# Memory projection inside the sampled softmax, norms inside the projections, and cross attention head by head

**Trace summary.** The page is one execution under the profiler, slowest core; times in us unless marked ns, Lnnn a source line. Parts: engine busy times, 40 slices in busy tenths (PEclk is TensorE's granted clock), DMA queues, the critical chain, the costliest instruction groups (busy, mean ns, idle before and its releaser), DMA issues. The chain is left out here.

```text
span 3254.3 us, 48589 instructions
## 1 busy us (share of the span) xinstructions
PE 2901.0 (89%) x19586; PEld 2249.2 (69%) x19586; DVE 832.8 (26%) x2609; ACT 322.5 (10%) x842; POOL 504.8 (16%) x558
## 2 busy tenths in 40 slices
PE   6999988879999836988889999999999999986776
PEld 5886877766544313865778999999888888853223
DVE  1114665547200020012113363200111111123222
ACT  1011100015200000001001211110000000000000
POOL 0000000000000000000000000011333333347775
PEclk9999998858699967999799999999999999989888
DMA  4443420015066358405134877898999999999998
GB/s 173 154 143 117 144 124 1 14 44 182 1 194 193 124 177 303 147 0 220 62 133 179 294 276 274 294 368 330 414 414 414 414 415 414 409 365 406 409 407 325
DMA packets 171037, 770.57 MB, mean 237 GB/s; under 512 B 20577, under 2 KB 39650, under 8 KB 124802
## 3 DMA queue, kind: packets, MB, share of 16 engines
q1 hardware_dynamic: 85874, 479.97, 39.7%
q0 software_dynamic: 76944, 281.05, 21.8%
q10 hardware_dynamic: 8064, 7.34, 0.7%
HBM read 758.81 MB, written 17.85 MB: 239 GB/s over the span
## 5 line engine op out<-in xcount | busy, mean ns | idle before, releaser
L1885 POOL DMA_INDIRECT zone<-in_peer_v,rows x528 | 494.9, 937 | 1498.0 <-DVE rows L2142 880.4
L1925 PEld LDWEIGHTS ps<-xT,ring 128*128 128x128 f32 x4096 | 483.2, 190 | 54.4 <-issue 54.4
L1925 PE MATMUL ps<-xT,ring 128*128 128x136 f32 x4096 | 503.9, 281 | 0.0
L1898 PE MATMUL ps<-xT,ring 128*128 128x128 f32 x4096 | 458.9, 275 | 1.1 <-DMA ring<-in_peer_u 1.1
L1898 PEld LDWEIGHTS ps<-xT,ring 128*128 128x128 f32 x4096 | 457.9, 192 | 1.8 <-DMA ring<-in_peer_u 1.3
L1965 PE MATMUL ps<-zone,W 128*32 128x512 f32 x2112 | 291.8, 676 | 67.1 <-DMA zone<-in_peer_v,rows 66.8
L1319 PE MATMUL ps<-pages,uT 128*128 128x512 f32 x512 | 227.4, 600 | 0.8 <-PEq L1125 0.8
L1965 PEld LDWEIGHTS ps<-zone,W 128*32 128x32 f32 x2112 | 61.2, 117 | 221.6 <-issue 108.9
L473 PE MATMUL ps<-hT,ring_in 128*128 128x264 f32 x896 | 201.4, 388 | 10.1 <-PEq L196 10.1
L473 PEld LDWEIGHTS ps<-hT,ring_in 128*128 128x128 f32 x896 | 171.4, 191 | 40.1 <-issue 10.5
L2168 DVE TENSOR_SCALAR hot<-ps,con 128x512 f32<-128x512 f32 x66 | 49.6, 751 | 527.3 <-PE ps L1939 527.2
(11 more groups left out here) (453 smaller groups left out, 2670.5 us busy)
## 6 DMA issues: line engine op xcount, KB each, us to landing
ring<-in_peer_u SPq DMA_DIRECT2D x256, 1024.0 KB, 7.8
ring_in<-in_w_in SPq DMA_DIRECT2D x48, 1024.0 KB, 4.9
pages<-in_k_pages SPq DMA_DIRECT2D x128, 384.0 KB, 3.7
ring<-in_w_out SPq DMA_DIRECT2D x16, 1024.0 KB, 5.5
ring<-in_peer_wq SPq DMA_DIRECT2D x16, 1024.0 KB, 4.7
zone<-in_peer_v,rows POOLq DMA_INDIRECT x528
o_win<-in_win SPq DMA_DIRECT2D x2, 4088.0 KB
vpages<-in_slc_v ACTq DMA_DIRECT2D x56, 128.0 KB, 3.3
```

The source lines that it names most:

```text
L1885: pool.indirect_dma_start(out=bufs[u % BUFS][:, c, :], out_offset=None, in_=table, in_offset=bass.IndirectOffsetOnAxis(ap=rows[:, t:t + 1] ...
L1898: mm = pe.matmul(ps[:, k, 0:P], ring[:, k, c * P:(c + 1) * P], hf[:, c, 0:P], start=(c == 0), stop=(c == KC - 1))
L1925: mm = pe.matmul(ps[:, j % 2, 0:TB], ring[:, k, c * P:(c + 1) * P], hf[:, c, P:T], start=(c == 0), stop=(c == KC - 1))
```

**Starting point.**

- median of 3 runs: 3263.77 us
- profiled execution: 3255.93 us
- its span: 3254.3 us
- mean granted TensorE clock: 0.918
- PE busy: 2901.0 us (89%)
- DVE / ACT / POOL busy: 832.8 / 322.5 / 504.8 us
- HBM: 239 GB/s over the span

**Computes.**

```python
def hybrid_layer(x, mem_k, mem_v, ...):
    h = rmsnorm(x, norm_mix_g);  u = h @ w_in
    o_rw = rwkv7_mix(u[..., :RW_COLS], ...)
    o_nsa = rmsnorm(nsa_attend(q, gates, kc, vc, ks, vs, kw, vw, ...), nsa_norm_g)
    x = x + concat([o_rw, o_nsa]) @ w_out
    qx = (rmsnorm(x, norm_x_g) @ xq).reshape(B, S, 4, 128) * 128 ** -0.5
    pa = softmax(einsum('bshd,bmhd->bhsm', qx, mem_k))
    x = x + einsum('bhsm,bmhd->bshd', pa, mem_v).reshape(B, S, 512) @ xo
    return x + peer_ffn(rmsnorm(x, norm_ffn_g), peer_wq, peer_sub_keys, peer_u, peer_v)

# prompt: the memory's keys and values are projected here, and are outputs too
mem_h = rmsnorm(mem_prompt, mem_norm_g)          # 256 x 2048
p_mem_k = mem_h @ xk;  p_mem_v = mem_h @ xv      # 256 x 512 each
# sampled tokens: keys and values of 256 memory tokens each come from a cache (4 MB each)
```

**Change tried.**

- **Window block and softmax block become one.** GpSimd loads the pages that ACT loaded (b = 1 and 3). The memory's norm and its first three key heads are computed in it: squares on ACT, sums on PE, and the DVE multiplies `mT` by the gain alone. The reciprocal root `rrm` is applied to the products instead. `xk` and `xv` are loaded in eight slices of 128 columns (1 MB, rows of 512 bytes) into two slots of `uT`, by SP (0 and 1) and ACT (2 to 7). `mT` is loaded in an earlier block.
- **Value block**: between its halves PE computes the fourth key head and the values in four column slices. Waits for pages are for a group of four pages of all sequences at once.
- **`out_project`** replaces `rms` "nsa", `project(w_out)`, `rms` "x" and `project(xq)`: the rwkv half of `cat` is multiplied in all four banks before the nsa half is scaled; squares of the next norm stand between tiles; `xg = x * gain` feeds `xq`, and the reciprocal root goes on its output.
- **`cross`** is one block from the scores to the experts' queries. It is pipelined by head; sampled scores and products are packed in four column groups; `xo`, residual store, norm and `peer_wq` follow. `mem_v` and `xo` are loaded at its start, `mem_k` in the block before. The first four `peer_u` tiles are loaded at its end.
- **`experts`**: HA and HB lie in two tensors, HB in pieces of 28 and 100 experts, so a pick of groups 32 to 65 takes two products a token.

```diff
 @@ value_pages, window and softmax block @@
-                @block.scalar
+                @block.gpsimd
+                def _(pool):
                     for m in range(4):
-                        value_pages(act, 1, m)
-                        value_pages(act, 3, m)
+                        value_pages(pool, 1, m, landed=s_vq[m])
+                        value_pages(pool, 3, m, landed=s_vq[m])
...
+    def mem_weights(eng, i):
+        src = d["xk"] if i < 4 else d["xv"]
+        eng.dma_start(slots[i % 2], src[:, :, (i % 4) * P:(i % 4 + 1) * P]).then_inc(s_tile[i % 2], 16)
...
 @@ value block, scalar @@
                         value_pages(act, VS + 1, m)
                         value_pages(act, VS + 3, m, 2, 2)
+                    for i in range(5, 8):
+                        act.wait_ge(s_mm, i - 1)
+                        mem_weights(act, i)
 @@ value block, tensor @@
+                        if half == 0:
+                            pe.wait_ge(s_tile[1], 32)
+                            for c in range(KC):
+                                km = pe.matmul(ps[:, 2, 0:TP], slots[1][:, c, :], mT[:, c, :], ...)
...
+                            for i in range(4, 8):
+                                pe.wait_ge(s_tile[i % 2], 16 * (i // 2 + 1))
+                                if i >= 5:
+                                    pe.wait_ge(s_out, i - 1)
+                                for m in range(2):
+                                    for c in range(KC):
+                                        km = pe.matmul(ps[:, 2 + (i + 1) % 2, m * P:(m + 1) * P],
+                                                       mT[:, c, m * P:(m + 1) * P], slots[i % 2][:, c, :], ...)
+                                km.then_inc(s_mm, 1)
 @@ out_project, tensor @@
+            for k in range(RING):
+                pe.wait_ge(landed[k], r0 * 16)
+                part(k, 0, range(8))
+            for k in range(RING):
+                part(k, 0, range(8, KC)).then_inc(used[k], 1)
+            for m in range(RING, KC):
+                part(k, i, range(KC)).then_inc(used[k], 1)
+                squares(m - 3)
 @@ cross, sync @@
+                sp.dma_start(cv, d["mem_v"]).then_inc(s_in, 16)
+                for c in range(4):
+                    sp.dma_start(wo[c], d["xo"][:, c, :]).then_inc(s_in, 16)
 @@ cross, tensor @@
+                for r in range(8):
+                    for a in range(4):
+                        n = 8 * a + r
+                        mm = pe.matmul(ps[32 * a:32 * a + 32, 4, 0:TP], Q[:, n * 32:(n + 1) * 32],
+                                       ck[:, n // 4, n % 4, :], ..., tile_position=(0, 32 * a))
...
+                pe.wait_ge(s_in, 80)
 @@ experts, pick @@
+                        for x, part in zip((0, SPLIT), HB):
+                            k = SPLIT if x == 0 else P - SPLIT
+                            mm = pe.matmul(ps[:, 3, c * P + x:c * P + x + k], hot[:, n % 2, c, :],
+                                           part[:, :, t - P], start=True, stop=True)
```

More of the change, by code:

```diff
@@ L315, in build @@
         credit(used + drained)
+        head = sb(top, "head", [P, HEAD])
         with ExitStack() as st:
[L317 to L335, removed]
@@ L354, in build @@
[L354 to L359 removed]
+            cat = head[:, 0:AT_UT].rearrange("p (c t) -> p c t", t=T)
+            uT = head[:, AT_UT:HEAD].rearrange("p (c t) -> p c t", t=T)
+            gate = sb(st, "gate", [P, 3])
+            ptab = sb(st, "ptab", [1, P], I32)
@@ L360, in build @@
+            nsa_sample(g, uT, cat, small, small_st, gate, ptab)
+        tail = sb(top, "tail", [P, TAIL])
+        zone = (head, tail)
+        xT = top.enter_context(nc.sbuf_tensor("xT", [P, KC, T], F32, side="right"))
+        ring = top.enter_context(nc.sbuf_tensor("ring", [P, RING, D], F32, side="right"))
+        out_project(g, zone, xT, ring)
+        q, keys, s_keys = cross(g, zone, xT, ring)
+        experts(g, xT, zone, q, keys, s_keys, ring)
         with nc.Block() as block:
@@ new lines, in turn, with product @@
+                    mm.then_inc(s_tr, 1)
+                def product(h):
+                    pe.wait_ge(s_cp, h + 1)
+                    for t in range(2):
+                        for m in range(2):
+                            mm = pe.matmul(ps[:, h, t * P:(t + 1) * P], memv[:, m, h * P:(h + 1) * P], pT[:, 2 * h + t, m, :],
+                                           start=(m == 0), stop=(m == 1))
+                    mm.then_inc(s_pv, 1)
+                turn(0)
+                turn(1)
+                product(0)
@@ new lines, in _ @@
+                turn(2)
+                product(1)
+                turn(3)
+                product(2)
+                turn(4)
+                product(3)
+                pe.wait_ge(s_cp, 5)
+                pe.wait_ge(s_in, 80)
+                for one in range(2):
+                    for m in range(2):
+                        for a in range(4):
+                            mm = pe.matmul(ps[32 * a:32 * a + 32, 4 + one, :], pT[:, 8, m, 32 * a:32 * a + 32],
+                                           cv[:, 2 * a + one, m, :], start=(m == 0), stop=(m == 1),
+                                           tile_position=(0, 32 * a))
@@ new lines, in _ @@
+                top(0)
+                top(1)
+                top(2)
+                weights(0)
+                top(3)
+                weights(1)
+                weights(2)
+                top(4)
+                weights(3)
+                take(0)
+                weights(4)
+                for h in range(1, 4):
+                    take(h)
+                dve.wait_ge(s_pv, 5)
+                dve.tensor_copy(both[:, 0, :], ps[:, 4, :])
+                dve.tensor_copy(both[:, 1, :], ps[:, 5, :]).then_inc(s_o, 1)
@@ L1801, in experts @@
     TB = T - P
-    SLACK = 4096
+    SLACK = 512
+    SPLIT = 28
+    head, tail = zone
     BUFS = 3
```

715 lines of the change are left out of this document (447 added, 268 removed).

**Forecast.** TensorE was taken as the bound from the experts' stage on, with DMA also at its limit; before that, each block's slowest engine. Terms summed to -143.6 us, giving 3112.3 profiled and 3120.2 us as median, range 3100 to 3150.

**Effect.** The kernel now needs 3.8% less time.

The changed kernel takes 3140.03 us, median of 8 runs (3131.38 to 3144.01), beside 3261.93 for the kernel before (8 runs). The ratio is 0.9624, 95% interval 0.961 to 0.9638. Forecast were 3120.2 us and a range of 3100 to 3150: the range held, the number was 20 us low. One run of a variant, late slices by GpSimd, took 10,611.8 us at a granted clock of 0.257 where its other five took 3116.8 to 3124.6; nothing here explains it, and no comparison rests on it.

A forecast was written before the change was run, and what follows sets the result against it.

The forecast's parts named there:

- (a): Window and softmax as one block, ending with the page-load queues: -17.6 us, bounds -17.6 to 0.
- The first rival: Issuers slower than their rows (GpSimd 1.9 us a page) and 512-byte-row slices landing late in (b): 3147 us, chance 0.18.
- (b): Value products: PE waits 17 us for weights behind ACT's 24 pages; +30.2 us, bounds +11 to +46.
- (c): Norm, w_out, x norm and xq in one block, the 12.63 us idle gone: -106 us, bounds -110 to -98.
- (d): Attention by heads, with late mem_v and xo loads in by 21.7 us: -24.6 us, bounds -30 to -15.
- (e): xo: 64 products as before, with 14 squares between: +6.2 us.
- (f): Residual, norm and wq without a block for residual and norm: -31.8 us, bounds -33 to -28.
- (g): Experts: cut picks add 0.6 us a group in 34 groups, covered by PE's DMA wait: 0.
- The third rival: Cut picks make the experts' tail PE-bound from +1.4 us a group: 3205 us mild, chance 0.03; 3270 in full, 0.02.
- The step to the median: Whole kernel: runs' median 7.8 us above the profiled execution, taking 3112.3 to 3120.2 us.
- the forecast's own range: Whole kernel's time if the forecast itself holds, without rivals: 3108 to 3134 us, chance 0.60.
- two rivals that did not come true: Slower issuers and late slices, 3147 us, chance 0.18; value-block weights early or waits overlapping, 3104 us, chance 0.12.

The follow-up runs named there:

- late slices by GpSimd: Changed kernel with the value block's loads of weight slices 5, 6 and 7 issued by GpSimd, not ACT: median 3120.7 us.
- two experiments: Against the changed kernel: loads of weight slices 5 to 7 moved from ACT to GpSimd, 3120.7 us; those loads left out, 3124.0 us.
- slices by ACT: Changed kernel with weight slices 0 and 1, still 512-byte rows, issued by ACT in place of SP: median 3133.7 us.
- combined: Changed kernel with whole slices in DRAM, slices 0 and 1 by ACT, 5 to 7 by GpSimd, mem_v and xo early: 3106.3 us.

**Why the prediction was right and where it was wrong.**

**(a) was wrong by 15 us.** The failed step is "1.3 for the window load with its loop entry, 0.9 for the two others (0.35 and a start each), then 47.4". It priced the issue of loads by their own length and took for granted that an issue behind them costs the same. Behind two slices of 512-byte rows and the window keys one issue took 14.44 us. A second step stood behind it: "With 0.5 for the block's end" holds for SP (0.44), but GpSimd's loads keep a block open until the last has landed, 6.6 us behind its issue. The variants put a price on each: 65.1 us as it is, 57.0 without the stall on SP, 52.2 with GpSimd's end earlier as well, beside the 50.1 of the prediction. The measured -2.6 lies within the bounds of (a), but those were drawn for a slow clock on TensorE, whose chain was done in time: that the bounds held was luck.

The first rival had the row size in it, but as slow landing in (b), and slow issue on GpSimd's side; both halves failed, though the time fell where this rival had put it, at 3132 to 3147. GpSimd kept 1.53 us a page. Its first issues beside sixteen scalings of the DVE were 2.12, 1.71 and 1.70 us apart, but in the kernel before, with the DVE idle, its first ones were 1.82, 1.72 and 1.70 us apart. So the rule of the Trainium skill on the shared port pair (SBUF — State Buffer, SBUF: two separate sides), weighed at 7 us, has at most 0.3 us to show here, and the row's spacing was the right choice. Two of the 32 issues, at 1147.58 and 1168.98, lasted 1.03 and 0.86 us and not 0.54, both while the DVE scaled SBUF tiles, and the next still began 1.54 and 1.53 us behind them; whether the rule is in those is not shown.

**(b) was right, size and mechanism**: +33.3 for +30.2. The wait was 19.59 for 17, and the queue behind ACT's 24 pages was its cause, as two experiments show. Its lower bound, 72.9, was measured at 72.3. "PE idle of some 17 us after the first value column, ended by a DMA into head" is the row shown.

**(c) was right in its sum**, 158.0 for 159. Its inner attribution was not: of the 12.63 us of idle the norm's chain accounts for 6.28, with 2.4 of slow clock behind it, and the rest was the wait for x at the end of the old block.

**(d)** TensorE's idle ended at 1481.17, 23.7 us into the block, where 21.7 was the estimate for the landing, and the 32 records took 6.47 for 5.5. Both are the size of terms, not the mechanism.

**(e) and (f)** came within 0.7 us.

**(g) was wrong by 4 to 7 us.** The step is "PE waits 1.40 us for DMA in each group of 10.2 (3064.61 to 3074.84), so **0**". A pick takes 2.47 us (2962.62 to 2965.09), +0.35 for the +0.6 expected, so the price was there and smaller; the cover wasn't there in all groups. The group of the earlier trace rows was one from the middle. Over the whole stretch TensorE waited for peer_v 33 times before, 63.2 us, and 26 times after, 39.3. The third rival had the direction; its threshold, nothing below +1.4 us a group, was wrong: +0.35 in each of 34 groups, 12 us of work, cost some 7 us.

**The start** was not priced at all, and is the part left open.

**The step to the median.** Adding 7.8 us took the place of one profiled execution among its runs for a property of the kernel. Between profiles of one kernel it swings both ways. Here it hid 13 of the 33 us that the sum of the stages was off, which was luck, and the time lies outside the forecast's own range of 3108 to 3134: the range that held is the one widened for two rivals that did not come true.

**What to carry to other kernels.**

When a load is moved ahead of others on a queue, price not its own issue but the next one's, and look at the row size of its source: a tensor laid out for whole loads becomes many short rows once it is loaded in slices, and laying it out by slice beforehand cost nothing in the measured time. Where a product waits for a load, look first at what stands ahead of that load on its issuing engine; here the wait of 19 us in the value block was its place behind 24 page loads, and that of 10 us in attention went when its loads were issued 30 us earlier (the 8.4 MB took 23.5 us at 358 GB/s, so it was their start that could move). The 13 us on SP's list were a matter of what the loads ahead looked like and of whose queue they stood on. Where GpSimd issues loads near a block's end, count their landing into the block. A cover read in one group of a long loop holds for the middle of the loop; ask for the count of waits over the whole stretch before writing 0.

**What the runs showed of the hardware.**

- One issue of a page load on SP took 14.44 us behind two weight slices of 16 rows of 512 bytes a partition and the window keys (14.25 to 14.90 in nine profiles). With the slices on ACT's queue, ACT took 15.90 us over the two and SP 47.47 us for its 32 pages. With rows of 8 KB on SP the 32 took 52.64 us, with whole slices on ACT 50.10.
- Where GpSimd's page loads were the last to end, the next block began 1.59 and 1.60 us behind the landing of the last one, 6.5 and 6.6 us behind its issue (slices by ACT, combined); behind SP's last issue it began after 0.44 us, before that load had landed.
- GpSimd issues a page every 1.53 us, also beside DVE scalings of SBUF tiles; only its first three gaps are longer, with the DVE idle too (1.82, 1.72, 1.70 us).
- 32 records of 512 columns in column groups took 6.47 us at a granted clock of 0.55 behind an idle of 10.12 us, and 3.64 us at 1.00 without the idle.
